# First projections of a hybrid diffusion layer: fp32 over all tokens, or three fp32r passes over two halves

## The diff under test

The stage's projections are made in three fp32r passes: weights and normalised rows are split into a high part (ScalarE, a copy to fp32r) and a low part (VectorE, the difference), and high x high, high x low and low x high are added in PSUM. The split rows of all tokens don't fit SBUF, so the stage walks two halves of 1,152 tokens (with two more on the inner side), each with all 12 tiles and then the two z tiles: 26 windows. Each tile's weights are loaded and split twice. The second half's rows are normalised during the first half's windows. VectorE's order in a window becomes: the five convolutions, norm, the low part of the next weight tile, rotation. The transposes of a tile come three windows behind its projection, not two. GpSimd's 64 row parts are spread over windows 3 to 23.

```diff
+    KH = KD // 2
+    OWN = T // 2
+    FROM = [0, OWN - PAD]
+    WIDE = OWN + PAD
+    CUTS = [[(0, CTX), (CTX, 450), (CTX + 450, 448)], [(0, 386), (386, 384), (770, 384)]]
+    GATES = [[(CTX, 448), (CTX + 448, 448)], [(PAD, 384), (PAD + 384, 384), (PAD + 768, 384)]]
+    SPLITS = [(0, 386), (386, 384), (770, 384)]
+    NBK = len(SPLITS)
+    SUMS = [(at, 384) for at in range(0, OWN, 384)]
+    NCH = OWN // P
+    TG = [(j, min(4, NCH - j)) for j in range(0, NCH, 4)]
+    NG = len(TG)
+    TAIL = [OWN + PAD, OWN]
+    AT = [0, 2 * PAD]
+    LATENT = [(CTX, 0, OWN - CTX), (0, OWN - CTX, OWN)]
+    HEADS = 2 * H
+    FULL = 3 * HEADS
+
+
+    TILES = []
+    for half in range(2):
+        TILES += [(half, h, kind) for h in range(H) for kind in range(3)] + [(half, None, u) for u in range(2)]
+    NP = len(TILES)
+    BLKS = [GATES[half] if h is None else CUTS[half] for half, h, _ in TILES]
+    ENDS = [sum(len(x) for x in BLKS[:p + 1]) for p in range(NP)]
+
+
+    NORMS = [(0, 0, 0), (0, 1, 1), (0, 2, 2), (1, 2, 0), (1, 0, 1), (1, 1, 0)]
+    PIECES = [[(0, CTX, 1), (CTX, 386, 0)]] + [[(0, SPLITS[b][1], 0)] for _, b, _ in NORMS[1:]]
+    DONE = [KH * sum(len(x) for x in PIECES[:i + 1]) for i in range(len(NORMS))]
+    SOURCES = [(0, 0), (1, 1), (2, 2), (4, 1), (5, 0), (None, 1)]
+
+    TOLD = [48 * min(n, H) + 32 * max(n - H, 0) for n in range(HEADS + 1)]
+    TOLD2 = [2 * TOLD[m // 2] + (TOLD[m // 2 + 1] - TOLD[m // 2]) * (m % 2) for m in range(2 * HEADS)]
...
+        hx = sbuf(nc, c, "hq", [P, 2, KD, WIDE], F32R)
+        wx = sbuf(nc, c, "wq", [P, 2, 2, KD * P], F32R)
+        xs = sbuf(nc, c, "xs", [P, 2, KD * 386])
...
+                def swap_pairs(half, r, kind):
+                    at, r0, r1 = LATENT[half]
+                    wd = OWN - at
                     sp.wait_ge(s.nrm, r + 1)
-                    for (to, at, wd), sem in zip(swap, s_sw):
-                        for q in range(4):
-                            sp.dma_start(to[q * QP:(q + 1) * QP], sl[(q ^ 1) * QP:((q ^ 1) + 1) * QP, kind, CTX + at:CTX + at + wd]).then_inc(sem, 16)
-
-                def stores(h):
+                    for q in range(4):
+                        sp.dma_start(swap[q * QP:(q + 1) * QP, 0:wd], sl[(q ^ 1) * QP:((q ^ 1) + 1) * QP, kind, at:OWN]).then_inc(s.sw, 16)
...
+                def load_weight(p):
+                    half, h, kind = TILES[p]
+                    wait(pool, s.wl, p - 2)
+                    pool.dma_start(w[:, p % 3], g.w_ch[3 * H + kind if h is None else kind * H + h]).then_inc(s_w[p % 3], 16)
...
+                pool.wait_ge(s.used, SLOTS)
+                for p in range(3):
+                    load_weight(p)
+                for i in range(NBK):
+                    add_squares(i, range(4))
                 load_row(0)
                 load_row(1)
+                first, last = 3, 24
+                for p in range(3, NP):
+                    load_weight(p)
+                    if p in (7, 10, 14):
+                        add_squares(NBK + (7, 10, 14).index(p), (0, 1))
+                    if p in (8, 11, 15):
+                        add_squares(NBK + (8, 11, 15).index(p), (2, 3))
+                    if p == 12:
+                        store_h(3)
+                    if p == 13:
+                        off, wd = SPLITS[NORMS[5][1]]
+                        pool.wait_ge(s.h3, 16)
+                        pool.dma_start(landing(0, wd), g.xT[:, :, FROM[1] + off:FROM[1] + off + wd]).then_inc(s.x4, 16)
+                    if p == 16:
+                        store_h(4)
+                        store_gate(0)
+                    if p == 17:
+                        store_h(5)
+                        store_gate(1)
+                    if first <= p < last:
+                        for i in range(ROWP * (p - first) // (last - first), ROWP * (p + 1 - first) // (last - first)):
+                            row_part(i)
...
+                def project(p, b):
+                    half = TILES[p][0]
+                    off, wd = BLKS[p][b]
+                    q = ENDS[p] - len(BLKS[p]) + b
+                    bank = ps[:, q % BANKS, 0:wd]
+                    if b == 0:
+                        pe.wait_ge(s.wl, p + 1)
+                    if p in (0, NP // 2):
+                        need = max(n for n, (at, _) in enumerate(SPLITS) if at < off + wd)
+                        pe.wait_ge(s.hl, 2 * (NBK * half + need + 1))
+                    if p == 0:
+                        pe.wait_ge(s.rowe, 4)
+                    wait(pe, s.ev, q - BANKS + 1)
                     for k in range(KD):
-                        last = nc.tensor.matmul(ps[:, b % BANKS, 0:wd], w[:, kind, k], hT[:, k, t0:t0 + wd],
-                                                start=(k == 0), stop=(k == KD - 1))
+                        high, low = (wx[:, p % 2, part, k * P:(k + 1) * P] for part in range(2))
+                        rh, rl = (hx[:, part, k, off:off + wd] for part in range(2))
+                        nc.tensor.matmul(bank, high, rh, start=(k == 0), stop=False)
+                        nc.tensor.matmul(bank, high, rl, start=False, stop=False)
+                        last = nc.tensor.matmul(bank, low, rh, start=False, stop=(k == KD - 1))
...
+                for p in range(NP):
+                    one, three = stage(p - 1), stage(p - 3)
+                    for b in range(len(BLKS[p])):
+                        project(p, b)
+                        if b == 0 and three and three[1] > 0:
+                            transpose(*three[0:2])
+                        if b == 0 and p in (4, 7, 11):
+                            norm_sums(NBK + (4, 7, 11).index(p), (0, 1))
+                        if b == 0 and p in (5, 8, 12):
+                            norm_sums(NBK + (5, 8, 12).index(p), (2, 3))
                     if one and one[1] < 2:
+                        sums(*one[0:2])
+                transpose(*stage(NP - 3)[0:2])
...
+                def high_rows(n):
+                    i, buf = SOURCES[n]
+                    off, wd = SPLITS[n % NBK]
+                    if i is None:
+                        act.wait_ge(s.x3, 16)
+                    else:
+                        normalised(act, i)
+                    if n >= NBK:
+                        act.wait_ge(s.proj, ENDS[NP // 2 - 1] - (1 if n == NBK else 0))
+                    for ks in (slice(0, KH), slice(KH, KD)):
+                        a(hx[:, 0, ks, off:off + wd], landing(buf, wd)[:, ks], ACT.Copy).then_inc(s.hh, 1)
+
+                def high_weight(p):
+                    act.wait_ge(s_w[p % 3], 16 * (p // 3 + 1))
+                    if p >= 2:
+                        act.wait_ge(s.proj, ENDS[p - 2])
+                    a(wx[:, p % 2, 0], w[:, p % 3].rearrange("p k c -> p (k c)"), ACT.Copy).then_inc(s.wh, 1)
...
+                for p in range(NP):
+                    one, three = stage(p - 1), stage(p - 3)
+                    nb = len(BLKS[p])
+                    if p == NP // 2:
+                        high_rows(NBK)
+                        high_rows(NBK + 1)
+                    evict(p, 0)
+                    if 0 < p < NP - 1:
+                        high_weight(p + 1)
+                    if three and three[1] > 0:
+                        copy_turned(*three[0:2])
+                    if p == NP // 2:
+                        high_rows(NBK + 2)
                     if one:
-                        activate(*one)
-                    if new:
-                        copy_raw(*new, range(BANKS, NB))
+                        activate(*one[0:3])
+                    for b in range(1, nb):
+                        evict(p, b)
                     if one and one[1] < 2:
-                        logs(*one)
-                    if two and two[1] > 0:
-                        copy_turned(*two)
-                    if one and one[1] < 2:
-                        reciprocal_roots(*one)
-                windows(nc.scalar, window)
+                        logs(*one[0:2])
+                        reciprocal_roots(*one[0:2])
+                    if p in (3, 6, 10):
+                        squares(NBK + (3, 6, 10).index(p), (0, 1))
+                    if p in (4, 7, 11):
+                        squares(NBK + (4, 7, 11).index(p), (2, 3))
+                    if p in (5, 8, 12):
+                        inverse_root(NBK + (5, 8, 12).index(p))
+                    if p in (8, 11, 13):
+                        modulate(NBK + (8, 11, 13).index(p))
+                copy_turned(*stage(NP - 3)[0:2])
...
+                def low_rows(n):
+                    buf = SOURCES[n][1]
+                    off, wd = SPLITS[n % NBK]
+                    for j, ks in enumerate((slice(0, KH), slice(KH, KD))):
+                        dve.wait_ge(s.hh, 2 * n + j + 1)
+                        v.tensor_tensor(hx[:, 1, ks, off:off + wd], landing(buf, wd)[:, ks], hx[:, 0, ks, off:off + wd],
+                                        ALU.subtract).then_inc(s.hl, 1)
+
```

(213 more changed lines are left out.)

364 lines of the change are left out of this document (149 added, 215 removed).

## What the kernel has to compute

```python
h = rmsnorm(x, norm1_w[i]) * (1 + sc1) + sh1
hc = rmsnorm(ctx, norm1_w[i]) * (1 + csc1) + csh1
...
qa, ka, va, za, aa, ba, ub, qn, kn, vn, gr = split_cols(h @ w_in)
...
def gdn_prep(q, k, v, a, b, conv_w, a_log, dt_bias, rotary):
    b_, t_, _ = q.shape
    qkv = jax.nn.silu(short_conv(jnp.concatenate([q, k, v], axis=-1), conv_w))
    q, k, v = jnp.split(qkv, [GDN_QK_W, 2 * GDN_QK_W], axis=-1)
    q = l2norm(q.reshape(b_, t_, GDN_HEADS, GDN_DK))
    k = l2norm(k.reshape(b_, t_, GDN_HEADS, GDN_DK))
    if rotary:
        q = axial_rope(q)
        k = axial_rope(k)
    q = q * (GDN_DK ** -0.5)
```

## Baseline

| | |
|---|---|
| measured, median of 3 | 3822.83 us (3820.81 to 3826.65) |
| the profiled execution | 3825.0 us, span 3823.5 us |
| mean granted TensorE clock | 0.977 |
| first projection of the stage | starts at 56.8 us |
| last gate projection of the stage ends | 548.5 us |
| busy from 100 to 200 us | PE 99.70, VectorE 64.31, ScalarE 37.39, GpSimd 88.78 us |
| the split of a weight tile, as later stages do it (128x1024) | ScalarE copy 1048 ns, VectorE subtraction 1223 ns |
| the whole kernel, busy share | PE 96%, VectorE 61%, ScalarE 43%, GpSimd 22% |

### Profiler output for the unedited kernel

The page is one execution under the profiler, slowest core; times in us unless marked ns, Lnnn a source line. Parts: engine busy times, 40 slices in busy tenths (PEclk is TensorE's granted clock), DMA queues, the critical chain, the costliest instruction groups (busy, mean ns, idle before and its releaser), DMA issues. The chain is left out here.

```text
span 3823.5 us, 58042 instructions
## 1 busy us (share of the span) xinstructions
PE 3659.4 (96%) x19520; PEld 2936.9 (77%) x19520; DVE 2323.0 (61%) x3546; ACT 1645.7 (43%) x3006; POOL 856.0 (22%) x812
## 2 busy tenths in 40 slices
PE   8999999999997999989999999996799999999998
PEld 3444459986777999968888888785688888888887
DVE  4655632555656999953534353444767777677775
ACT  4333333334654666642424332322344445444452
POOL 3888500011106666610000000000000010000100
PEclk9999999999999999989999999997899999999999
DMA  7455455131115433344535352443477676766763
GB/s 283 155 144 142 119 182 130 57 86 45 26 46 183 125 118 122 96 160 125 177 105 170 99 172 73 152 154 130 145 214 226 214 220 206 214 224 215 219 209 92
DMA packets 258768, 570.97 MB, mean 149 GB/s; under 512 B 38971, under 2 KB 117339, under 8 KB 256347
## 3 DMA queue, kind: packets, MB, share of 16 engines
q1 hardware_dynamic: 225612, 451.18, 37.2%
q0 software_dynamic: 33040, 118.25, 10.4%
HBM read 458.27 MB, written 100.73 MB: 146 GB/s over the span
## 5 line engine op out<-in xcount | busy, mean ns | idle before, releaser
L3072 DVE TENSOR_TENSOR sb_we_low<-sb_we,sb_we_high 128x1024 fp32r<-128x1024 f32 x384 | 466.6, 1223 | 121.5 <-ACT sb_we_high L3023 121.5
L3023 ACT ACTIVATE sb_we_high<-sb_we 128x1024 fp32r<-128x1024 f32 x377 | 392.2, 1048 | 142.3 <-PE ey L2987 142.3
L2430 DVE TENSOR_TENSOR sb_wm_low<-sb_wm,sb_wm_high 128x1024 fp32r<-128x1024 f32 x127 | 155.4, 1224 | 393.6 <-ACT sb_wm_high L2340 393.6
L344 PE MATMUL p_ps<-sb_hT,sb_ring 128*128 128x512 f32 (+1 forms) x960 | 373.2, 549 | 0.0
L344 PEld LDWEIGHTS p_ps<-sb_hT,sb_ring 128*128 128x128 f32 x960 | 181.9, 190 | 186.2 <-issue 181.3
L2281 PE MATMUL pg<-sb_hb_high,sb_wm_high 128*128 128x512 f32 x768 | 303.3, 395 | 8.7 <-DVEq L2402 4.6
L2282 PE MATMUL pg<-sb_hb_low,sb_wm_high 128*128 128x512 f32 x768 | 300.4, 391 | 0.0
L2283 PE MATMUL pg<-sb_hb_high,sb_wm_low 128*128 128x512 f32 x768 | 300.1, 391 | 0.0
L2970 PE MATMUL eg<-sb_xe_parts,sb_we_high 128*128 128x512 f32 x1024 | 260.5, 396 | 1.6 <-DVE sb_xe_parts L3067 1.6
L2970 PE MATMUL eu<-sb_xe_parts,sb_we_high 128*128 128x512 f32 x1024 | 259.1, 395 | 0.0
L2932 POOL DMA_INDIRECT out<-sb_ybe,sb_ti x32 | 51.0, 1595 | 880.7 <-DVE sb_ybe L3107 822.7
(11 more groups left out here) (418 smaller groups left out, 8675.7 us busy)
## 6 DMA issues: line engine op xcount, KB each, us to landing
sb_we<-in_w_ex SPq DMA_DIRECT2D x384, 512.0 KB, 4.5
sb_wm<-in_w_gates SPq DMA_DIRECT2D x96, 512.0 KB, 3.6
sb_stage<-in_w_mod_row POOLq DMA_DIRECT2D x64, 256.0 KB, 3.6
sb_stage<-h_d SPq DMA_DIRECT2D x32, 512.0 KB, 4.3
sb_wm<-in_w_br SPq DMA_DIRECT2D x32, 512.0 KB
sb_ring<-in_w_ch POOLq DMA_DIRECT2D x19, 512.0 KB, 5.2
sb_gr<-gc_d SPq DMA_DIRECT2D x36, 256.0 KB, 3.8
sb_lk<-k_d SPq DMA_DIRECT2D x36, 256.0 KB, 4.0
```

Of the source, the lines that this page charges most:

```text
L344: last = nc.tensor.matmul(ps[:, b % BANKS, 0:wd], w[:, kind, k], hT[:, k, t0:t0 + wd], start=(k == 0), stop=(k == KD - 1))
L2430: v.tensor_tensor(wl[n], w[n], wh[n], ALU.subtract).then_inc(s.wl, 1)
L3023: nc.scalar.activation(wh[:, n % CUT], w[:, n % RAW], ACT.Copy).then_inc(s.wh, 1)
L3072: v.tensor_tensor(wl[:, n % CUT], w[:, n % RAW], wh[:, n % CUT], ALU.subtract).then_inc(s.wl, 1)
```

## A guess before measuring

The prediction took TensorE to bound the first stage: 90 us less for fp32r projections, 34 back for later starts, GpSimd and other waits, so about 55 us saved and 3770 us, range 3747 to 3806.

## Timing with the edit

Change in run time: +1.2%.

The changed kernel takes 3869.22 us (median; 3865.39 to 3876.31), the kernel before 3821.82 us in the same comparison: a ratio of 1.0124, with a 95% interval of 1.0106 to 1.0141. It is 47 us slower; 55 us faster had been forecast.

A forecast was written before the change was run, and what follows sets the result against it.

The forecast's parts named there:

- 34 for waits: First stage: 4 us before the first projection, 10 at the second half, 10 for GpSimd ending later, 10 for other waits.
- TensorE's new work: First-stage projections: 1,968 fp32r passes over 763,000 columns take about 340 us instead of 430, 90 us less.
- close, but under TensorE over three windows: First-stage windows: VectorE needs about 16 us in two of three, TensorE near 16 us on average, so VectorE stays under.
- the right suspect: First stage: GpSimd, tighter than VectorE, needs near 400 us for 64 row parts, weight loads behind; ends some 10 us later.
- The allowances: First stage, later starts: 4 us for splits ahead of the first projection, 10 us where the second half's rows are split.
- The other side: First stage: evict, convolve, norm, exchange, rotate and GpSimd's late weights stretch 26 windows over 19 us; 3835 us; slower 0.07.

## Afterwards

### Why the prediction was wrong

**The main cause.** In the changed kernel VectorE, not TensorE, sets the length of the 16 windows with a rotation, mostly through the wait for the exchanged rows, which its new order leaves uncovered. With the exchange and its wait left out the kernel took 3820.3 us instead of 3869.2, that is, the time before (3821.4 us in that comparison). And with two of the three passes left out, 227 us of TensorE's work by the forecast's rate, it took 3841.8 us: only 27 us less. In the forecast's own sum, TensorE's stretch was to fall by 90 us and get back 34 for waits. It fell by 76, got back 81 for standing still (87 us for 6) and 35 for the low clock, and so came out 40 us longer.

**TensorE's new work was roughly right.** The forecast put 1,968 passes at one column per cycle and 10 ns, about 340 us, 90 us less than in fp32. In a steady stretch passes of 384 columns are 0.176 us apart, where that rate gives 0.170: some 12 us over all passes. An estimate of all of TensorE's work in the stretch at full clock, busy time times granted clock, is 445.3 x 0.92 = 410 us in the changed kernel and 421.7 x 0.97 = 409 us with the exchange and most row parts left out (the clock has two digits, so a few us either way). Before it was 485.8 us at 1.00. So the saving is some 76 us, not 90; about 35 us of it (445 less 410) were then paid for the low clock behind stops (the granted clock was 0.50 to 0.71 behind each of its 15 stops of over 3 us), a term that the forecast didn't have.

**The step that failed: "close, but under TensorE over three windows".** It took VectorE's window as 16 us and let heavy and light windows average out. Both halves of that were wrong.
- The heavy windows took 21.6 and 23.4 us. The convolution and norm were costed at half of the long tile, 8.5 us, and in the timeline they ran 8.9 us from 391.06 to 399.99. But the 16 us leave only some 2 us for the exchange, beside 1.2 us for the split and 4 us for the rotation: 5.7 and 6.8 us were waited after the split, 82.6 us in 16 rotations. In the kernel before three convolution operations covered it, and 6.2 us were left. Halving the tile doubled the number of rotations and halved each operation that could cover one, and the order put the convolution ahead of norm, where it covers nothing. The time from norm's end until the rotation can start hardly fell: 6.9 and 7.9 us, and 8.1 us at a rotation of the kernel before. The rotation itself took 5.8 us (406.86 to 412.62), not the 4 that its three operations take undisturbed (1.36 us each).
- Windows don't average, by the waits; no run tested it with a second buffer. The next convolution writes the tile that TensorE's sums of squares read at the window's end, so after a light window VectorE waited for TensorE (41.9 us in all) instead of working ahead; in the heavy ones TensorE waited for VectorE. Each window costs the longer of the two.

**GpSimd: the right suspect, by the wrong road.** The forecast had its row parts and late weight loads end the stage 10 us late. They weren't late: ScalarE, which splits the weights first, waited for no weight load in the stretch, and GpSimd itself waited 111.3 us for VectorE's splits. But with 56 of the 64 row parts left out the kernel took 3836.5 us, 33 us less, because VectorE's convolutions of 1,154 columns then took 1.52 us instead of 1.80. The forecast took VectorE's times from the old mean and named this contention only on GpSimd's side. That mean was already taken beside a busy GpSimd (2938 ns for 2,306 columns, so 1.47 us for half); why the same neighbour cost more in the changed kernel was not tested.

**The two together.** Without the exchange and with few row parts the kernel took 3797.5 us, 72 us less than the changed one, where the two alone sum to 82. That still isn't the 3770 of the forecast. TensorE's stretch was 30 us shorter than before, not 56, though its idle time had grown by 34 us (6 to 40), just what the forecast had added up for waits: 14 us are missing from TensorE's saving, and 13 us (421.7 less 409) went to the low clock. Behind the stretch the next stage's first matmul waited 13.5 us, as in the changed kernel, instead of 6.0. There the last transposes and the stores of v and z are issued behind the last projection, up to 594.5 us; before, one store was, at 549.2 us. That these hold it back is likely, but was not tested.

**The allowances** were 4 us ahead of the first projections and 10 us at the second half. The first projection started only 0.8 us later, but TensorE waited 10.1 us for split rows in the first window. At the second half it stood still for 7.9 us ahead of the first projection and 3.2 us before the last block, 11.1 us in all, as forecast.

**The other side was named, with a price.** The prediction's way to a slower kernel was the chain through evict, convolve, norm, exchange and rotate with windows of over 19 us, and 3835 us. The windows came out at 19.9 us on average over three from 391 to 451 us, the time 34 us above even that. The chain was right, GpSimd's late weights as a part of it were not. A slower kernel had been given a chance of 7%.

**What the orders show.** With norm between the convolution operations, as in the kernel before, and the split behind norm, the kernel took 3839.3 us, 30 us less: the exchange's wait fell from 82.6 to 22.6 us, and 28.6 us of waiting for ScalarE's high part of the weights came instead. With the split alone taken forward it took 3885.5 us, 16 us more. So the order alone gives back 30 of the 47 us lost. The order of the change is nearly free of waits for ScalarE's part (4.1 us) and pays for that with the one for the exchange.

### What to carry to other kernels

When tiles are halved, redo the sum for the engine that works serially on each tile: what does not shrink with the tile (here the exchange by DMA and the split of the weights) is paid twice as often and has half the work to hide behind. Before averaging heavy and light windows, look for a single-buffered tile between the engines; where there is one, sum the longer engine window by window. A saving on the busiest engine counts only until the next engine's path through the same window, and leaving out most of its work is a quick way to see how far that is.

### What the runs showed of the hardware

- After stops of 5.65 and 5.69 us TensorE's granted clock was 0.66 and 0.61 in the 5 us in which its work resumed, and behind the first passes of 386 columns came every 0.32 us, for some 3 us, instead of every 0.18. Over the stage it was 1.00 before, 0.92 after, and 0.69 with one pass of three.
- A `scalar_tensor_tensor` of 1,154 columns on VectorE took 1797 ns beside GpSimd's products and sums and 1519 ns with an eighth of them; VectorE's busy time in the stage fell by 51 us. This slowed the engine on the path, while GpSimd itself had 111 us to spare.
